# The second projection of a two-block network, in groups of some 481 columns

### What is the reference?

```python
IN_COLS = 4 * FOX_WIDTH + FOX_HEADS + 4 * RET_WIDTH      # 4104
h = _rms(x) * (1.0 + scale_m) + shift_m                  # (1, 256, 1024)
proj = jnp.einsum('bsd,de->bse', h, w_in)                # (1, 256, 4104)
fq, fk, fv, f_og = four 512-column parts                 # 8 heads of 64
f_logit = proj[..., o_ff:o_rq]                           # 8 columns
rq, rk, rv, r_gate = four 512-column parts               # 4 heads of 128
fq, fk = _rms(fq) * q_norm_gain, _rms(fk) * k_norm_gain
log_f = jax.nn.log_sigmoid(f_logit + b_forget)
fox = _forgetting_attention(fq, fk, fv, log_f)
fox = _rms(fox) * fox_out_gain * jax.nn.sigmoid(f_og)
ret = _retention(_rope_2(rq), _rope_2(rk), rv)
ret = _rms(ret) * ret_out_gain * jax.nn.silu(r_gate)
x = x + gate_m * (jnp.concatenate([fox, ret], -1) @ w_out)
```

### Which lines change?

The columns are put in another order (RQ, RK, FF, FQ, FK, RV, FV, RG, FOG). Block 0 stays 256 columns wide. The other 3848 columns, the eight forgetting columns among them, are cut into eight groups of 480 to 482 columns, and each group is two blocks, one for each half of the contraction (4 slices of 128). A group takes one bank for each tile of tokens and accumulates over both its blocks; each token tile is copied out by itself. The forgetting block, its copy and its transposes are gone: VectorE reads the logits from the copied columns. The first rope step stands after block 2 where it stood after block 1, the second after block 4 where it stood after block 3.

```diff
-FQ, FK, FV, FOG, FF, RQ, RK, RV, RG = np.cumsum([0, 512, 512, 512, 512, 8, 512, 512, 512]).tolist()
-PROJ2 = RG + 512
+IN2 = dict(zip(("FQ", "FK", "FV", "FOG", "FF", "RQ", "RK", "RV", "RG"),
+               np.cumsum([0, 512, 512, 512, 512, 8, 512, 512, 512]).tolist()))
+IN2_ORDER = ("RQ", "RK", "FF", "FQ", "FK", "RV", "FV", "RG", "FOG")
+RQ, RK, FF, FQ, FK, RV, FV, RG, FOG = np.cumsum([0] + [8 if c == "FF" else 512 for c in IN2_ORDER[:-1]]).tolist()
+PROJ2 = FOG + 512
+
+
+GROUPS = {"proj2": (256, 738, 1218, 1700, 2180, 2662, 3142, 3624, 4104)}
+GROUP_FROM = {"proj2": 1}
+HK = KD // 2
+
+
+def group_of(b):
+
+    kind, j = b[0], b[-1]
+    if kind not in GROUPS or j < GROUP_FROM[kind]:
+        return None
+    g, part = divmod(j - GROUP_FROM[kind], 2)
+    c0, c1 = GROUPS[kind][g:g + 2]
+    return g, part, c0, c1 - c0
+
+
+def group_with(kind, c):
+
+    return max(g for g, c0 in enumerate(GROUPS[kind][:-1]) if c0 <= c)
...
+        part_of_group = group_of(b)
+        if evac_now and (part_of_group is None or part_of_group[1]) and b[0] not in ("up", "out", "mem_o", "ffn_out", "out2", "mlp_out"):
             evac(s)
 
     def steps(some):
...
-    after = {0: [], 1: [("rope2", 0)], 2: [("diag", 4)], 3: [("rstd_row", 4), ("rope2", 1)],
-             4: [("turn_ret", 0), ("turn_ret", 1)],
-             5: [("turn_ret", 2), ("turn_ret", 3), ("forget",), ("final_norm",)],
+    after = {2: [("diag", 4), ("rope2", 0)], 3: [("rstd_row", 4)],
+             4: [("rope2", 1), ("turn_ret", 0), ("turn_ret", 1)],
+             5: [("forget",), ("turn_ret", 2), ("turn_ret", 3), ("final_norm",)],
              6: [("log_f",), ("fox_square", 0)], 7: [("forget_sum",), ("fox_norm", 0)],
...
+    def half_rows(a, kind, j):
+
+        _, part, c0, n = group_of((kind, j))
+        return a[D // 2 * part:D // 2 * (part + 1), c0:c0 + n].reshape(HK, P, n).transpose(1, 0, 2).reshape(P, -1)
...
-        proj2=lambda j: columns(w["w_in_2"][0], *PROJ2_BLOCKS[j]),
+        proj2=lambda j: half_rows(w_in_2, "proj2", j) if j else columns(w_in_2, 0),
...
+        def count(s):
+
+            grouped = group_of(blocks[s])
+            return HK * grouped[3] if grouped else KD * width(s)
+
+        def in_rows(x, s):
+
+            x = x[:, 0:count(s)]
+            return x.rearrange("p (k n) -> p k n", k=HK) if group_of(blocks[s]) else x
+
+        def slot(tile, s):
+
+            grouped = group_of(blocks[s])
+            if grouped:
+                return place(tile, s).rearrange("p (k n) -> p k n", k=HK)[:, :, 0:grouped[3]]
+            return place(tile, s)[:, 0:count(s)]
...
+        def wait_columns(eng, kind, c, n):
+
+            wait_evacuated(eng, (kind, group_with(kind, c + n - 1), NT - 1))
...
+            def group_product(s, cut):
+
+                kind = blocks[s][0]
+                g, part, _, n = group_of(blocks[s])
+                keys = [(kind, g, t) for t in range(NT)]
+                w_hi, w_lo = weights(s)
+
+                def bank_of(t):
+                    if part:
+                        return banks[lease[keys[t]][0]]
+                    return claim(keys[t], 2 + t if g == 0 else "stream")
+
+                def slices(t, out, ks):
+
+                    tok = slice(t * P, t * P + P)
+                    for k in ks:
+                        x1, x2 = u_hi[:, HK * part + k, tok], u_lo[:, HK * part + k, tok]
+                        nc.tensor.matmul(out, x1, w_hi[:, k, :], start=(part == k == 0), stop=False,
+                                         skip_group_check=True)
+                        nc.tensor.matmul(out, x1, w_lo[:, k, :], start=False, stop=False, skip_group_check=True)
+                        last = nc.tensor.matmul(out, x2, w_hi[:, k, :], start=False,
+                                                stop=(part == 1 and k == HK - 1), skip_group_check=True)
+                    if part and k == HK - 1:
+                        fill(last, keys[t])
+                    return last
+
+                if kind == "proj2" and g == 0:
+                    outs = [bank_of(t)[:, 0:n] for t in range(NT)]
+                    for k in range(HK):
+                        split_of(5)(HK * part + k)
+                        for t in range(NT):
+                            last = slices(t, outs[t], (k,))
+                else:
+                    for t in half(NT, cut):
+                        last = slices(t, bank_of(t)[:, 0:n], range(HK))
+                if cut == 0:
+                    return
+                if part:
+                    used_at[s] = (keys[NT - 1],)
+                    return
+                used_at[s] = ("block_used", sum(x[0] == "block_used" for x in used_at.values()) + 1)
+                last.then_inc(sem("block_used"), 1)
+
             def take(s, cut=None):
 
                 kind, j = blocks[s][0], blocks[s][-1]
                 key = ("block", s)
-                if kind == "proj2" and PROJ2_BLOCKS[j][0] == FF:
-                    ps = claim(key, "stream")
-                    w_hi, w_lo = weights(s)
-                    last = product(ps[0:FH, 0:T], [
-                        (w_hi[:, k, :], w_lo[:, k, :], u_hi[:, k, :], u_lo[:, k, :]) for k in range(KD)])
-                elif kind == "proj" and j == 8:
+                if group_of(blocks[s]):
+                    return group_product(s, cut)
...
-            def forget():
-
-                ps = claim(("forget",), "turn")
-                wait_evacuated(pe, ("block", where["proj2", FF_BLOCK]))
-                for t in range(NT):
-                    last = nc.tensor.transpose(ps[:, FH * t:FH * t + FH], logit_t[:, t * P:t * P + P],
-                                               ident[0:FH, 0:FH])
-                fill(last, ("forget",))
...
                 x = raw_ready(act, ("split", s))
-                n = KD * width(s) if width(s) != 256 else BLOCK
                 if s >= SPLIT:
                     wait_used(act, s - SPLIT)
-                nc.scalar.copy(place(hi, s)[:, 0:n], x[:, 0:n]).then_inc(sem("hi_ready"), 1)
+                nc.scalar.copy(slot(hi, s), in_rows(x, s)).then_inc(sem("hi_ready"), 1)
...
+                if group_of(blocks[s]):
+                    g, _, c0, n = group_of(blocks[s])
+                    if kind == "proj":
+                        act.wait_ge(sem("rstd_ready"), RSTD_ORDER[0] + 1)
+                    for t in range(NT):
+                        ps = wait_filled(act, (kind, g, t))
+                        if kind == "proj":
+                            ins = nc.scalar.activation(proj[:, t, c0:c0 + n], ps[:, 0:n], ACT.Copy,
+                                                       scale=rstd[:, 0, t:t + 1])
+                        else:
+                            ins = nc.scalar.copy(proj2[:, t, c0:c0 + n], ps[:, 0:n])
+                        free(ins, (kind, g, t))
...
-                n = KD * width(s) if width(s) != 256 else BLOCK
                 dve.wait_ge(sem("hi_ready"), s)
-                tt(place(lo, s)[:, 0:n], x[:, 0:n], f32(place(hi, s)[:, 0:n]), ALU.subtract) \
-                    .then_inc(sem("lo_ready"), 1)
+                tt(slot(lo, s), in_rows(x, s), f32(slot(hi, s)), ALU.subtract).then_inc(sem("lo_ready"), 1)
...
             def forget():
-                key = ("forget",)
-                ps = wait_filled(dve, key)
+                wait_columns(dve, "proj2", FF, FH)
                 dve.wait_ge(sem("gains_loaded"), 16 * 5)
-                free(tt(logit[:, :, :], ps[:, 0:NT * FH].rearrange("p (t h) -> p t h", t=NT),
-                        b_forget.unsqueeze(1).broadcast_to([P, NT, FH]), ALU.add), key)
-                wait_evacuated(dve, key)
+                tt(logit[:, :, :], proj2[:, :, FF:FF + FH], b_forget.unsqueeze(1).broadcast_to([P, NT, FH]),
+                   ALU.add).then_inc(sem("logit_ready"), 1)
```

More of the change, by code:

```diff
@@ L166, in block @@
             add("hidden", hidden.pop(0))
-        if evac_now and b[0] not in ("up", "out", "mem_o", "ffn_out", "out2", "mlp_out"):
+        part_of_group = group_of(b)
+        if evac_now and (part_of_group is None or part_of_group[1]) and b[0] not in ("up", "out", "mem_o", "ffn_out", "out2", "mlp_out"):
             evac(s)
@@ L473 @@
 S_QA, S_KA, S_QC, S_KSW, S_QI, S_KI, S_KB, S_QB = 0, 2, 4, 6, 8, 10, 11, 12
[L474 to L478, removed]
 SMALL = ["c_2", "cmp_w2_k", "cmp_w2_v", "b_forget_2", "q_norm_gain_2", "k_norm_gain_2", "fox_out_gain_2", "ret_out_gain_2"]
@@ L517, in weight_stream @@
     up = np.reshape(w["w_up"][0], (-1, D))
+    w_in_2 = np.concatenate([w["w_in_2"][0][:, IN2[c]:IN2[c] + (8 if c == "FF" else 512)] for c in IN2_ORDER], 1)
     of = dict(
@@ L644, in two_blocks_kernel @@
         tail_t = summed[0:TAIL, 1, :]
-        logit_t = summed[0:FH, 1, :]
         before_relu = prob_t
@@ L662, in width @@
                 return min(256, PROJ - 256 * b[1])
-            return PROJ2_BLOCKS[b[1]][1] if b[0] == "proj2" else 256
+            return 256
         def shaped(flat, what, s=None):
```

(38 more changed lines are left out.)

### What does the profiler show before the change?

One profiled execution on the slowest core, in us unless ns is written; L12 is line 12 of the kernel. 1 busy time (PEld: TensorE's weight loads), 2 busy tenths in 40 slices (PEclk: granted clock), 3 DMA queues, 4 the chain that ended last, 5 costly groups with the idle time before them and its releaser, 6 DMA issues.

```text
span 750.7 us, 15016 instructions
## 1 busy us (share of the span) xinstructions
PE 742.7 (99%) x6374; PEld 733.2 (98%) x6374; DVE 601.2 (80%) x897; ACT 376.9 (50%) x506; POOL 30.6 (4%) x22
## 2 busy tenths in 40 slices
PE   8999999999999999999999999999999999999998
PEld 8999999999999999999999999999999999999997
DVE  5756889889897788998998788979787886687554
ACT  6558255745676533443434547356556553434330
POOL 0000000004000000000000000201110000000000
PEclk9999999999999999999999999999999999999999
DMA  9844373342843459999987336655344565678511
GB/s 336 319 153 146 110 275 113 113 139 108 309 174 115 169 173 389 334 349 329 335 306 271 138 127 230 224 174 219 103 173 139 205 224 173 224 281 301 201 58 56
DMA packets 24113, 156.07 MB, mean 208 GB/s; under 512 B 3568, under 2 KB 3696, under 8 KB 6000
## 3 DMA queue, kind: packets, MB, share of 16 engines
q1 hardware_dynamic: 24048, 155.13, 57.6%
HBM read 154.07 MB, written 1.05 MB: 207 GB/s over the span
## 4 chain that ended last, share of the span: by engine, by line
PE 95%; DVE 2%; ACT 1%; DMA 1%; issue 1%; DVEq 0%; SPq 0%
PE bank L786 17%; PE bank L787 16%; PE bank L788 16%; PE bank L867 9%; PE bank L870 9%; PE bank L869 9%; PE bank L794 3%; PE bank L796 3%; PE bank L797 3%; PE bank L1272 2%; PE bank L1239 1%; PE bank L1249 1%; PE bank L1169 1%; DMA sb_raw<-in_stream 1%; PE bank L1322 0%
## 5 line engine op out<-in xcount | busy, mean ns | idle before, releaser
L1742 DVE TENSOR_TENSOR sb_lo<-sb_raw,sb_hi 128x2048 fp32r<-128x2048 f32 (+1 forms) x116 | 261.7, 2259 | 74.5 <-ACT sb_hi L1406 74.1
L1406 ACT CAST sb_hi<-sb_raw 128x2048 fp32r<-128x2048 f32 (+1 forms) x116 | 217.8, 1882 | 100.7 <-PE bank L870 49.3
L786 PE MATMUL bank<-sb_u_hi,sb_hi 128*128 128x256 f32 (+2 forms) x696 | 195.4, 281 | 0.0
L787 PE MATMUL bank<-sb_u_lo,sb_hi 128*128 128x256 f32 (+2 forms) x696 | 192.7, 277 | 0.0
L788 PE MATMUL bank<-sb_u_hi,sb_lo 128*128 128x256 f32 (+2 forms) x696 | 192.6, 277 | 0.0
L786 PEld LDWEIGHTS bank<-sb_u_hi,sb_hi 128*128 128x128 f32 (+2 forms) x696 | 129.6, 186 | 3.0 <-issue 2.2
L787 PEld LDWEIGHTS bank<-sb_u_lo,sb_hi 128*128 128x128 f32 (+2 forms) x696 | 129.8, 186 | 0.3
L788 PEld LDWEIGHTS bank<-sb_u_hi,sb_lo 128*128 128x128 f32 (+2 forms) x696 | 129.7, 186 | 0.2
L867 PE MATMUL bank<-sb_hid_hi,sb_hi 128*128 128x256 f32 x432 | 119.3, 276 | 0.0
L870 PE MATMUL bank<-sb_hid_hi,sb_lo 128*128 128x256 f32 x432 | 119.2, 276 | 0.0
L869 PE MATMUL bank<-sb_hid_lo,sb_hi 128*128 128x256 f32 x432 | 119.2, 276 | 0.0
(11 more groups left out here) (368 smaller groups left out, 1330.3 us busy)
## 6 DMA issues: line engine op xcount, KB each, us to landing
sb_raw<-in_stream SPq DMA_DIRECT2D x140, 1024.0 KB, 5.2
sb_raw<-in_stream SPq DMA_DIRECT2D x4, 256.0 KB, 6.6
sb_raw<-in_stream SPq DMA_DIRECT2D x2, 512.0 KB, 8.5
sb_mem_t<-in_mem SPq DMA_DIRECT2D x1, 1024.0 KB, 4.8
out<-sb_h SPq DMA_DIRECT2D x4, 256.0 KB, 2.2
sb_const<-in_constants SPq DMA_DIRECT2D x1, 830.0 KB, 10.8
sb_h<-in_x SPq DMA_DIRECT2D x1, 572.0 KB, 3.6
sb_h<-in_x SPq DMA_DIRECT2D x1, 512.0 KB, 7.0
```

Of the source, the lines that this page charges most:

```text
L786: nc.tensor.matmul(out, a_hi, b_hi, start=(i == 0), stop=False)
L787: nc.tensor.matmul(out, a_hi, b_lo, start=False, stop=False)
L1406: nc.scalar.copy(place(hi, s)[:, 0:n], x[:, 0:n]).then_inc(sem("hi_ready"), 1)
L1742: tt(place(lo, s)[:, 0:n], x[:, 0:n], f32(place(hi, s)[:, 0:n]), ALU.subtract) \
```

### How long did it take before?

| | before |
|---|---|
| median of 3 runs | 752.87 us (751.75 to 753.01) |
| span of the profiled execution | 750.7 us |
| TensorE matmul (PE) busy | 742.7 us, 99%, 6374 instructions |
| VectorE (DVE) busy | 601.2 us, 80% |
| ScalarE (ACT) busy | 376.9 us, 50% |
| share of PE in the chain that ended last | 95% |
| granted TensorE clock | 0.9 or more in all 40 slices |

### Did it help?

Change in run time: +0.31%.

The changed kernel is slower: 754.78 us (median) against 752.73 us for the kernel before on the same chip, ratio 1.0031, 95% interval 1.0018 to 1.0043. The forecast was 748.1 us. One of the changed kernel's six executions took 2631.42 us and is left out of the ratio; the other five took 754.19 to 756.37 us.

A forecast was written before the change was run, and what follows sets the result against it. The prediction took TensorE's instruction stream to bound the second projection. Gains of 5.0, 0.8 and 0.2 us make 6.0, less 1.2 for waits: 752.87 - 4.8 = 748.1 us, range 745.3 to 751.2.

The forecast's parts named there:

- 6.0 us of gain on TensorE's path: Second projection: 5.0 us from fewer, longer matmuls, 0.8 us from the first block's input wait, 0.2 us from two small transposes.
- TensorE is never idle there, so the time is the number of matmuls times what one takes: Second projection: TensorE busy 20.00 of 20 us, so its time is instruction count times time per instruction.
- The 113 ns: Second projection before the change: 20 us over 177 records per instruction, making 744 old matmuls 84.1 us.
- A long matmul takes some 206 ns, because a longer stream hides a cost per instruction: Second projection: 384 matmuls of 481 columns at 206 ns take 79.1 us, 5.0 us less than the old ones.
- The argument from short float32 records: 64-column records take 108 ns, close to 113 ns, so part of the 113 ns is a cost per instruction.
- The first block waits for its input, 0.8 us: First block: a new k starts each 0.79 us where six matmuls need 0.68; long matmuls remove this wait, 0.8 us.
- Give back 1.2 us for waits that surface: Second projection: VectorE's work is unchanged with little room, so some waits surface; 1.2 us taken off the gain.
- the strongest way to slower: Second projection: 1.91 us cast ahead of copies at seven boundaries returns 13.4 us, about 760 us; slower 0.07.

### Why was the prediction wrong?

The main cause of the slower time is one wait: TensorE stood still for 3.75 us from 466.4 us on, because the fourth group of columns needed the two PSUM banks of the third and ScalarE had not copied them out. ScalarE was late because it stood for 6.17 us in its step for the forgetting logits, waiting for VectorE, and the copies came behind that step in its order. Behind the wait the clock fell from 2.4 to 1.2 GHz for some 3 us, another 1.6 us. These 5.35 us are more than the 2.8 us that the rest of the change saves. With the fourth group in two other banks, and nothing else changed, the kernel took 750.61 us where the kernel before took 752.23; with the banks as they are and the logit step put ahead of the second rope step it took 749.16.

The forecast was 6.0 us of gain on TensorE's path less 1.2 us for waits. Measured in the stage were 2.8 us of gain less 5.35 us for one wait and the clock behind it. Both terms were mis-sized, by 3.2 and 4.15 us.

- "TensorE is never idle there, so the time is the number of matmuls times what one takes" was right as a way to count for the kernel before, and for the changed one outside of the wait. The 113 ns, read from one stretch, was too low: from each start to the next instruction's the 744 old matmuls took 87.6 us and not 84.1, since some 180 of them ran at 117.8 ns and some 20 took about 200 ns or more, mostly behind other work.
- "A long matmul takes some 206 ns, because a longer stream hides a cost per instruction" was wrong. In undisturbed stretches a matmul of 480 columns took 216.1 ns and one of 482 took 218.1, from one start to the next. Per column that is 0.450 and 0.452 ns; 256 columns at 113.3 ns are 0.443 and at 117.8 ns 0.460. The wide matmul saved nothing by being wide; 384 x (217.1 - 206) = 4.3 us of the forecast were never there, and the 384 took 85.5 us in place of 79.1. With groups of 512 columns a matmul took 233.3 ns, 0.456 ns per column. What the matmuls gained, 2.1 us, is about what fewer columns account for, since the eight forgetting columns no longer bring 24 matmuls of 256: 744 x 256 = 190,464 against 384 x 481 = 184,704, at 0.45 ns 2.6 us. The argument from short float32 records, which took 108 ns each, did not carry over to a stream of float32r.
- On the same step, the Trainium skill, "TensorE: Matmul & The Clock Gate", section "Back-to-back issue gap", gives for an isolated matmul N / 2.4 + 2.5 ns at the full clock, from which an estimate for 480 columns is 202.5 ns. The traces here do not agree for float32r: 216.1 ns for 480, 233.3 for 512 and 113.3 or 117.8 for 256.
- "The first block waits for its input, 0.8 us" was the right mechanism and a little too large: over the block's 48 matmuls, 433.64 to 439.68 us, the pace before was 125.7 ns where undisturbed it is 113.3, 0.6 us, and in the changed kernel the first group runs at its full pace of some 218 ns from its second matmul on.
- "Give back 1.2 us for waits that surface" is the step that turned the sign. The right mechanism was named, as the strongest way to slower: a group holds both banks, so the next one waits for ScalarE's copy. It was sized as a cast of 1.91 us at each of seven boundaries. In fact there are six, since the first group has banks of its own, and five of them cost nothing: the bank of a token tile is wanted again 12 x 216 ns = 2.6 us after it is filled, and a copy takes some 0.6 us where ScalarE is free. At the other one ScalarE stood in a step that waited 6.17 us for VectorE, with two table loads of 1.28 us, two copies and a cast between that and the bank's copy. The size of such a wait is read from what the copying engine itself may be waiting for, not from its longest own instruction.
- The order by itself was not at fault. With the old blocks of 256 columns and the rope steps as late as in the changed kernel, ScalarE's logit step began at 464.3 us and the copy of block 6 at 469.3, about as late as the third group's copy in the changed kernel (469.4), and the time was 753.14 against 753.26 us: the next block had the other bank. A first try at this, which also moved the logit step ahead of two transposes, took 757.5 against 752.23 us for a reason of its own (the logits held a bank for transposes).
- The clock behind the wait was left out of the forecast altogether. Between 471.4 and 474.4 us the changed kernel's granted clock was 0.50, and nine matmuls ran where some fourteen fit at the full one (3.0 us at 216 ns). In the two runs without the wait the granted clock stays at 1.00. Of all seven traces, the three in which TensorE waited 3.6 us or more for another engine (3.75, 3.6 and 4.4 us) have a mean granted clock of 0.995 to 0.997, the four others 1.000. The Trainium skill, "TensorE: Matmul & The Clock Gate", "Part 1: The HAM clock gate", names the same two levels, 1.2 and 2.4 GHz, and idle time as what leads to the lower one; the trace agrees, with a fall behind 3.75 us without a matmul.

### What carries over to other kernels?

Giving one unit of work both of a pair of PSUM banks ends the double buffering: the copy that had a whole block's time (5.4 us here) now has half of one half of a group (2.6 us). Before doing so, follow the copying engine's own order back from each copy, to every step in it that waits for another engine; one late step of 6 us there cost more here than the change saved. And take the price of a wider matmul from the same data type at two widths, or assume that it goes by columns: here 0.44 to 0.46 ns per column at 256, 480, 482 and 512.

### What was not expected of the hardware?

The same 256-column float32r matmuls run at one of two paces, 113.3 or 117.8 ns from start to start, and in the stretches looked at they keep it until something else breaks the stream. It isn't the code that picks it: in the stretch from 183.6 to 202.3 us, ahead of anything that the change touches, the kernel before and the changed kernel do the same matmuls at a full granted clock. The kernel before (window, span, busy us and instructions by engine, clock, DMA):

```profile
183.60:202.30 18.70, 18.70 (x161) 18.70 (x160) 18.52 (x24) 14.42 (x19) 0.00 (x0) 1.00 0.89 337
```

The changed kernel:

```profile
183.60:202.30 18.70, 18.70 (x167) 18.70 (x166) 18.51 (x24) 14.60 (x19) 0.00 (x0) 1.00 0.88 337
```

161 records against 167 (with those that reach over the ends): 117.8 and 113.3 ns from start to start, over some 166 matmuls 0.7 us between two executions. That is a third of the difference between the medians of the two kernels (2.05 us), and here it fell in favour of the changed one. Of the seven traces, four ran this stretch at 117.8 ns and three at 113.3, and both kernels' variants are among either. What sets the pace was not tried. The extra time over one column per cycle of 2.4 GHz grows with the width, against the notion of a fixed cost per instruction: 6.6 or 11.1 ns at 256 columns, 16.1 at 480, 17.3 at 482 and 20.0 at 512. At the lower level there was none: the matmuls of 480 columns behind the wait followed each other by 400 ns, one column per cycle of 1.2 GHz.
